# A mixture-of-experts layer: routing on the unnormalized sum, an eleventh weight place, and longer weight runs

**Profiler page.** How to read it: one execution, slowest core, us unless ns; L and a number is a source line. 1 busy time by engine, 2 the same in 40 slices (tenths; PEclk the granted TensorE clock), 3 DMA queues, 4 the chain that set the end, 5 groups by cost and what they waited for, 6 DMA issues and landing times.

```text
span 1094.0 us, 13066 instructions
## 1 busy us (share of the span) xinstructions
PE 1032.1 (94%) x5103; PEld 408.5 (37%) x5103; DVE 224.6 (21%) x634; ACT 151.9 (14%) x378; POOL 20.6 (2%) x49
## 2 busy tenths in 40 slices
PE   6999999999999999999999999999999999999995
PEld 5686644333333333333333333333333333323331
DVE  2344443111111111111111111111121111010113
ACT  2323331100110001111111111111100111000102
POOL 4001000000000000000000000000000000000000
PEclk9999999999999999999999999999999999999998
DMA  9972466999999999999999999999999999999994
GB/s 276 315 304 78 155 226 251 429 429 428 425 429 429 426 429 430 427 429 429 428 428 428 430 426 430 428 427 430 428 427 428 427 428 427 428 428 426 430 426 173
DMA packets 43994, 423.26 MB, mean 387 GB/s; under 512 B 9060, under 2 KB 13208, under 8 KB 19384
## 3 DMA queue, kind: packets, MB, share of 16 engines
q1 hardware_dynamic: 43752, 422.37, 93.0%
q10 hardware_dynamic: 208, 0.39, 0.1%
HBM read 421.70 MB, written 1.05 MB: 386 GB/s over the span
## 4 chain that ended last, share of the span: by engine, by line
PE 67%; DMA 27%; DVE 4%; issue 1%; ACT 0%; SPq 0%; DVEq 0%
DMA ring<-in_w_up_dram 27%; PE ps L988 25%; PE ps L1015 16%; PE ps L1027 4%; PE ps L954 4%; PE ps L778 4%; PE ps L855 3%; PE ps L785 2%; PE ps L971 2%; PE ps L806 1%; DVE work L1405 1%; PE ps L961 1%; DVE work L1425 1%; PE ps L881 1%; PE ps L997 1%
## 5 line engine op out<-in xcount | busy, mean ns | idle before, releaser
L988 PE MATMUL ps<-ring,work 128*64 128x512 f32 x2048 | 452.7, 596 | 16.5 <-DMA ring<-in_w_up_dram 15.7
L988 PEld LDWEIGHTS ps<-ring,work 128*64 128x64 f32 x2048 | 142.5, 137 | 324.2 <-issue 287.2
L1015 PE MATMUL ps<-ring,work 128*64 128x512 f32 x1024 | 226.8, 596 | 21.8 <-DVE work L1425 21.8
L1414 DVE TENSOR_SCALAR work<-ps 128x512 f32<-128x512 f32 x32 | 22.2, 692 | 675.7 <-PE ps L988 675.7
L1015 PEld LDWEIGHTS ps<-ring,work 128*64 128x64 f32 x1024 | 71.1, 137 | 157.0 <-issue 131.5
L685 ACT ACTIVATE work<-work 128x512 f32<-128x512 f32 x32 | 20.2, 632 | 480.9 <-DVE work L1414 480.9
L1027 PE MATMUL ps<-work 64*128 64x512 f32 x256 | 63.6, 615 | 0.7 <-ACT work L697 0.7
L954 PE MATMUL ps<-xs,work 128*64 128x512 f32 x256 | 60.4, 593 | 0.3 <-DVE work L1391 0.3
L697 ACT ACTIVATE work<-ps 128x512 f32<-128x512 f32 x32 | 19.1, 597 | 236.6 <-PE ps L1015 236.6
L778 PE MATMUL ps<-ring 128*128 128x256 f32 x192 | 42.5, 380 | 0.0
L778 PEld LDWEIGHTS ps<-ring 128*128 128x128 f32 x192 | 36.1, 191 | 4.9 <-issue 0.4
(11 more groups left out here) (224 smaller groups left out, 499.2 us busy)
## 6 DMA issues: line engine op xcount, KB each, us to landing
ring<-in_w_up_dram SPq DMA_DIRECT2D x128, 2048.0 KB, 36.6
ring<-in_w_down_dram SPq DMA_DIRECT2D x64, 2048.0 KB, 37.0
ring<-in_w_in_dram SPq DMA_DIRECT2D x8, 1024.0 KB, 9.9
ring<-in_w_out_dram SPq DMA_DIRECT2D x2, 1024.0 KB, 13.0
ring<-in_w_out_dram SPq DMA_DIRECT2D x1, 2048.0 KB, 7.9
ring<-in_w_in_dram SPq DMA_DIRECT2D x2, 768.0 KB, 10.7
xt<-in_x_dram SPq DMA_DIRECT2D x2, 512.0 KB, 3.9
ring<-in_w_in_dram SPq DMA_DIRECT2D x4, 256.0 KB, 8.6
```

Source lines behind the costliest of these rows:

```text
L988: t = pe.matmul(UP[h * 64:h * 64 + 64, a, :], xgT[:, k, :], w[:, j * 2 * F + c * 512:j * 2 * F + (c + 1) * 512], start=False, stop=(k == K ...
L1015: t = pe.matmul(ps[h * 64:(h + 1) * 64, XG, :], aT[:, j, u * 64:u * 64 + 64], w[:, j * D + h * 512:j * D + (h + 1) * 512], start=(u == 0 a ...
L1414: dve.tensor_scalar(t1, up_pairs[:, 0], 7.0, None, ALU.min).then_inc(swi, 1)
```

**Old kernel.**

| what | value |
|---|---|
| median of three executions | 1095.45 us |
| the profiled execution | 1095.82 us, span 1094.0 us |
| TensorE matmul busy | 1032.1 us (94%) |
| VectorE / ScalarE / GpSimd busy | 224.6 / 151.9 / 20.6 us |
| DMA moved | 423.26 MB, mean 387 GB/s |
| chain that ended last | TensorE 67%, DMA 27%, VectorE 4% |
| expert weight loads | 128 of w_up and 64 of w_down, 2048.0 KB each |

**Computes.**

```python
x = x + concat([o_moba, o_nsa], -1) @ w_out          # 256 x 1024
h = rmsnorm(x, ffn_norm_g)                           # x * rsqrt(mean(x*x) + eps) * g
logits = h @ w_router + b_router                     # 256 x 32
top_val, top_idx = top_k(logits, 4)
wts = softmax(top_val)
for each expert e, for its tokens:                   # 32 experts
    u = h @ w_up[e] + b_up[e]                        # 1024 -> 2048: 8 MB of weights
    g, v = min(u[0::2], 7), clip(u[1::2], -7, 7)
    a = g * sigmoid(1.702 * g) * (v + 1)
    y = a @ w_down[e] + b_down[e]                    # 1024 -> 1024: 4 MB of weights
    x[token] += wts[token, e] * y
out = rmsnorm(x, final_norm_g)
```

**Patch.** Routing: the router's gain is multiplied into its weights ahead of time, the logits are taken from the unnormalized sum and multiplied by the reciprocal root afterwards, and the list of expert 0 carries that factor into the gather, which reads the sum itself. Tile 0 is turned, routed and placed between pieces of the last projection, of which the last half is cut in two pieces of 256 columns. The top four are marked by value in place of by index. The scaled copy of x, the attention output, the score buffer and the keys move into one tensor of the size of a place, which takes a unit of expert 1 once, after the projection. From expert 7 (and but for the last one) the weights are loaded in pairs of units, with 32768 contiguous bytes a partition where there were 16384; for that the rows of w_up are spread over partitions by fours, the up product reads its 512 columns as 64 stretches of eight, and the first experts and the last take halves of such runs. At the start VectorE builds the identity, both tiles of x are loaded first, and the first products wait for half of the turned x at a time.

```diff
+        extra = sb("extra", [P, UNIT])
...
-        up_v = w_up.rearrange("o e (u p j) f -> (o e) u p (j f)", p=P, j=2)
-        down_v = w_down.rearrange("o e (u p j) d -> (o e) u p (j d)", p=P, j=4)
+        up_v = w_up.rearrange("o e (u p j) f -> (o e) u p (j f)", p=P, j=4)
+        down_v = w_down.rearrange("o e (p j) d -> (o e) p (j d)", p=P)
...
+            def load_pair(e, i, place, loaded):
+
+                if i < 2:
+                    sp.dma_start(place, up_v[ds(e, 1), i].rearrange("a p f -> p (a f)")).then_inc(loaded, 16)
+                else:
+                    sp.dma_start(place, down_v[ds(e, 1)].rearrange("a p f -> p (a f)")).then_inc(loaded, 16)
...
+            for g in range(EXPERT_UNITS, UNITS + 1):
+                if g == 6:
+                    sp.wait_ge(job_done, job_at["om11"] + 1)
+                elif g < 9:
+                    sp.wait_ge(pv_done, NSLOT)
+                else:
+                    sp.wait_ge(half_done, 5)
+                load_unit(1, g - EXPERT_UNITS, single(g), single_in(g)[0])
+            for g in range(UNITS + 1, SINGLES * EXPERT_UNITS):
+                used(g - UNITS - 1 if g <= 2 * UNITS else g - UNITS)
+                load_unit(g // EXPERT_UNITS, g % EXPERT_UNITS, single(g), single_in(g)[0])
...
+            with sp.Fori(0, (E - 1 - SINGLES) // CYCLE) as m:
+                for r in range(CYCLE):
+                    load_pairs(m * CYCLE + (SINGLES + r), r)
+            for b in range(E - 1 - (E - 1 - SINGLES) % CYCLE, E - 1):
+                load_pairs(b, (b - SINGLES) % CYCLE)
...
             for u in range(EXPERT_UNITS):
-                if u == 0:
-                    sp.wait_ge(job_done, job_at["om11"] + 1)
-                elif u < 3:
-                    sp.wait_ge(pv_done, NSLOT)
-                elif u == 3:
-                    sp.wait_ge(proj_done, NT)
-                else:
-                    sp.wait_ge(up_used, u - 3)
-                load_unit(1, u, ring[:, unit_at(1, u), :], unit_in[unit_at(1, u)])
-            with sp.Fori(0, (E - 2) // CYCLE) as m:
-                for r in range(CYCLE):
-                    load_block(m * CYCLE + (2 + r), (2 + r) % CYCLE, m * CYCLE + (2 + r))
+                g = EXPERT_UNITS * (E - 1) + u
+                used(g - UNITS)
+                load_unit(E - 1, u, single(g), last_in[u])
...
+                            pe.wait_ge(xT_ready, 2 + 2 * (k // 4))
...
+            def gather_tile(n):
+                for h in range(2):
+                    t = pe.matmul(ps[h * 64:(h + 1) * 64, XG, :], pm[:, n, :], xt[:, n, h * 512:(h + 1) * 512],
+                                  start=(n == 0), stop=(n == 1), skip_group_check=True)
+                return t
...
+                        row = w[:, j * 2 * F:(j + 1) * 2 * F].rearrange("k (p h x) -> k p h x", h=2, x=8)
                         for a in range(2):
                             for h in range(2):
-                                c = 2 * h + a
                                 t = pe.matmul(UP[h * 64:h * 64 + 64, a, :], xgT[:, k, :],
-                                              w[:, j * 2 * F + c * 512:j * 2 * F + (c + 1) * 512],
+                                              row[:, a * 64:(a + 1) * 64, h, :],
...
-            pe.wait_ge(router_in, 32)
-            route(0)
-            pe.wait_ge(half_added, 2)
+            project(ps[:, 2, :], 0, 0, 512, 4).then_inc(half_done, 1)
+            project(ps[:, 3, :], 0, 512, 1024, 4).then_inc(half_done, 1)
+            project(ps[:, 4, :], 1, 0, 512, 4).then_inc(half_done, 1)
+            wait_job_read(pe, "om10", "om11")
+            turn_x2(0, range(0, 4), PJ[0], 1, 0)
+            turn_x2(0, range(4, 8), PJ[1], 2, 0)
+            project(ps[:, 5, 0:256], 1, 512, 768, 4).then_inc(half_done, 1)
+            pe.wait_ge(router_in, 33)
+            route(0, range(0, 4), 1)
+            route(0, range(4, 8), 2).then_inc(logits_done, 1)
+            turn_x2(1, range(0, 4), PJ[0], 3, 1)
+            project(ps[:, 6, 0:256], 1, 768, 1024, 4).then_inc(half_done, 1)
+            turn_x2(1, range(4, 6), PJ[1], 4, 2)
+            pe.wait_ge(m_ready, 1)
             pe.wait_ge(const_ready, 7)
+            pe.matmul(ps[:, PLACES[0], 0:E], upper[:], M[:, 0, :], start=True, stop=True).then_inc(pos_done, 1)
+            pe.matmul(ps[:, PLACES[1], 0:E], ones[:], M[:, 0, :], start=True, stop=False)
+            turn_x2(1, range(6, 8), PJ[0], 5, 3)
+            route(1, range(0, 4), 3)
+            route(1, range(4, 6), 4)
+            route(1, range(6, 8), 5).then_inc(logits_done, 1)
             pe.wait_ge(bup_in, 32)
+
+            pe.wait_ge(pm0_ready, 1)
+            gather_tile(0)
+            pe.wait_ge(m_ready, 2)
+            pe.matmul(ps[:, PLACES[1], 0:E], upper[:], M[:, 1, :], start=False, stop=True).then_inc(pos_done, 1)
+            keep_warm(2)
+            pe.wait_ge(pm_ready, 1)
+            gather_tile(1).then_inc(xg_done, 1)
             up_bias(0, False)
-            norm_turn(1)
-            route(1).then_inc(logits_done, 1)
-
-            pe.wait_ge(half_added, 3)
-            keep_warm(9)
-            pe.wait_ge(m_ready, 1)
-            b = ps[:, OUT[1][1], :]
-            pe.matmul(b[:, 0:E], upper[:], M[:, 0, :], start=True, stop=True)
-            pe.matmul(b[:, E:2 * E], ones[:], M[:, 0, :], start=True, stop=False)
-            pe.matmul(b[:, E:2 * E], upper[:], M[:, 1, :], start=False, stop=True).then_inc(pos_done, 1)
-            keep_warm(2)
-            gather(0, first=True)
-            keep_warm(3)
             gather_turn(0)
             keep_warm(3)
-            up(0, False, in_ring(0, 0), biased=True)
+            up(0, False, in_singles(0), biased=True)
...
+            cols, lane = z[:, 0, 0:P], z[:, 1, 0:32]
+            link(dve.memset(cols[:, 0:1], 0.0))
+            for k in range(7):
+                w = 1 << k
+                link(dve.tensor_scalar(cols[:, w:2 * w], cols[:, 0:w], float(w), None, ALU.add))
...
+            def top_of(n):
+
+                dve.wait_ge(logits_done, n + 1)
+                link(dve.scalar_tensor_tensor(out=lg[:, n, 0:E], in0=ps[:, LOGITS[n], 0:E],
+                                              scalar=rstd[:, 2 + n:3 + n], in1=br, op0=ALU.mult, op1=ALU.add))
+                link(dve.max(top[:, n, :], lg[:, n, 0:E]))
+                link(dve.tensor_copy(top4[:, n, 0:TOPK], top[:, n, 0:TOPK]))
+                link(dve.match_replace(out=lgx[:, n, :], in_to_replace=top4[:, n, :], in_values=lg[:, n, :],
+                                       imm_value=TAKEN))
+                dve.tensor_scalar(M[:, n, :], lgx[:, n, 0:E], TAKEN, None, ALU.is_equal).then_inc(m_ready, 1)
...
+            def pick_tile(n, place):
+                return dve.tensor_scalar(pm[:, n, :], iota_t[:, 0:TOK], place(n), rstd[:, 2 + n:3 + n],
+                                         ALU.is_equal, ALU.mult)
...
+            add_piece(0)
+            add_piece(1)
+            mean(2, ((0, 4),))
+            add_piece(2)
+            invert(2)
+            add_piece(3)
             dve.wait_ge(iotas_ready, IOTAS)
-            link(dve.tensor_tensor(lg, ps[:, OUT[1][0], 0:2 * E].rearrange("p (n e) -> p n e", n=2),
...
+            top_of(0)
+            add_piece(4)
+            dve.wait_ge(part_added, 5)
+            dve.tensor_tensor_reduce(dump[1][:, 256:512], xt[:, 1, 768:1024], xt[:, 1, 768:1024], 1.0, 0.0,
+                                     ALU.mult, ALU.add, sq_sum[:, 3, 2:3]).then_inc(squared[1], 1)
+            mean(3, ((0, 6), (1, 3)), 3)
+            place_of(0)
+            pick_tile(0, listed(0)).then_inc(pm0_ready, 1)
+            invert(3)
+            top_of(1)
+            place_of(1)
+            pick_tile(1, listed(0)).then_inc(pm_ready, 1)
```

More of the change, by code:

```diff
@@ L32 @@
 BIG = 1e33
+LOW = -3e38
+TAKEN = 3e38
 EPS = 1e-5
@@ L63, in hybrid_layer @@
     UNITS = 10
+    PAIRS = UNITS // 2
     CYCLE = 5
+    SINGLES = 7
     TAIL = 22
@@ L94, in hybrid_layer, with spot @@
         ps = ctx.enter_context(nc.psum_tensor("ps", [P, 8, 512], F32))
+        def spot(u):
+            return (u + UNITS - 1) % UNITS
         ring = sb("ring", [P, UNITS, UNIT])
[L98 to L104, removed]
+        extra = sb("extra", [P, UNIT])
+        wout_nsa = ring[:, spot(6), :].rearrange("p (k d) -> p k d", k=4)
+        wout_moba = ring[:, spot(9), :].rearrange("p (k d) -> p k d", k=4)
+        mqT, mkT, nqT = (ring[:, spot(7), i * 1024:(i + 1) * 1024].rearrange("p (a q) -> p a q", a=4)
+                         for i in range(3))
+        mv = ring[:, spot(7), 3072:4096].rearrange("p (n d) -> p n d", n=2)
+        xT = ring[:, spot(8), 0:2048].rearrange("p (k q) -> p k q", k=KD)
+        tabs = ring[:, spot(8), 2048:4096].rearrange("p (h q) -> p h q", h=8)
+        gfin = ring[:, spot(5), 0:D]
+        xs = extra[:, 0:2048].rearrange("p (n d) -> p n d", n=NT)
+        oT = extra[:, 0:2048].rearrange("p (k q) -> p k q", q=S)
+        z = extra[:, 2048:3584].rearrange("p (a b) -> p a b", a=4)
```

(225 more changed lines are left out.)

187 lines of the change are left out of this document (71 added, 116 removed).

**Forecast.** The loads were taken to bound the kernel in the expert phase; eleventh place 4.9, routing 4.7, longer runs 2 and head 1 sum to about 12.5 us, hence 1083 us, 8 times in 10 between 1076 and 1090.

**Effect.** New time over old: 0.9895, so faster.

The changed kernel took 1083.8 us (median of four executions, 1082.27 to 1084.41) against 1095.5 us: the ratio is 0.9895, with an interval of 0.9875 to 0.9915. That is 11.7 us less, about 1%. The profiled execution (1082.27 us, span 1080.1) is the fastest of its four, so the two traces differ by 13.9 us, about 2 us more than the medians.

The account below looks back on a forecast made before the run.

Parts of the forecast that it names:

- the eleventh place: Load queue's dry gap before the first refill: one more place lets one more unit load there, 4.9 us.
- the longer runs: Weight loads of 24 experts, 705 us of streaming: counted as 2 us, as the flat rate looks like a ceiling.
- The end is set by the first refill: Expert phase: the end is set by when loads begin to stream without a gap, before at 179.85, and units left.
- Routing: Projection's end to first up product: projection ends 2.5 us later, then 7.5 us follow; product starts about 171.5, 4.7 us earlier.
- the head: Start of the kernel: the shorter head may give 1 us.
- Two units issued at 164 us: Load queue before the first refill: two units issued at 164 fill it for 9.8 us, so the gap closes.
- The tail: After the last unit of w_up is used at 1068.15: a tail of 26 us, which the change leaves alone.
- The strongest way to a slower kernel: Up product reading stretches of eight: a fifth longer, an expert costs TensorE 30.3 us, end about 1161 us; slower 0.06.

**Why the prediction was right.**

The main cause: the loads of the expert weights stream almost without a gap from the first refill to the last unit, and the change issues that refill 5.5 us earlier (174.37 in place of 179.85), with one unit less to load behind it (4.0 us) and a higher rate (431 GB/s in place of 428, 4.4 us). These make 13.9 us, which is what the two traces differ by (1094.0 and 1080.1); the medians differ by 11.7, as the profiled execution of the changed kernel was its fastest. Of 12.5 us forecast, 11.7 were measured, and the 1083 us of the forecast were 1083.8. That the sum came so near is in part luck: the eleventh place was put about 1 us too high and the longer runs 1 to 2.5 us too low.

**The end is set by the first refill, and by the units and the rate behind it.** Right. With twenty idle products put ahead of expert 0, the refill moved by 4.95 us and the span by 4.8, although TensorE, at 27.5 us an expert against 29.2 of the loads (12.58 MB at 431 GB/s), has all it needs for another 500 us. That the loads and not TensorE are the limit is shown by the kernels in which TensorE's own work stayed the same: without the eleventh place 4.0 us more were left behind the refill, and with the weights loaded again in 16 KB runs 4.5 us more. A late start is not caught up: a place that isn't freed keeps the loads standing, and time that the loads lose is lost for good. A busy TensorE in that stretch says nothing about what bounds the kernel.

**The eleventh place, 4.9 us.** Right in kind, somewhat too large: without it, 909.7 and not 905.7 us were left behind the refill, which is 4.0 us (3.6 by the medians). Some of the rest goes with a dip of the rate, about where the place drops out again (it is used once, and the ring is back at ten). Windows of the changed kernel:

```profile
...
222.00:224.00 2.00, 2.00 (x14) 0.49 (x12) 0.00 (x0) 0.23 (x1) 0.00 (x0) 1.00 0.98 418
...
224.00:226.00 2.00, 2.00 (x14) 0.49 (x8) 0.00 (x0) 0.63 (x2) 0.00 (x0) 1.00 0.99 311
...
226.00:228.00 2.00, 2.00 (x12) 0.72 (x10) 0.00 (x0) 0.00 (x0) 0.00 (x0) 1.00 0.97 418
...
```

For 2 us the loads move 311 GB/s, which costs about 0.5 us at 428. Two variants that keep the eleventh place have such a dip too (303 from 224 us, and 295 from 230 us where the refill was 5 us later); the two without it and the kernel before have none. The last 0.4 us stay open.

**Routing 4.7 us and the head 1 us.** The sum, 5.7, was right (5.5); its parts were not. The last 24 matmul records of the projection ahead of the routing begin at 144.66 and not 146.58 (chain that ended last, the changed kernel and then the one before):

```profile
...
144.66 10.50 PE ps L931 x24
...
```

```profile
...
146.58 10.50 PE ps L855 x24
...
```

So in these two traces all that lies ahead brings 1.9 us; in four variants of the changed kernel with the same start, the load behind the attention's last product is issued between 143.88 and 145.31, where the kernel before has 145.81, so 0.5 to 1.9. That leaves 3.6 us for the routing. No run takes the head or the routing back alone, so this split is read from traces and not tested. The projection ends 2.2 us later against its start, as estimated (2.5), but from there to the up product it is 9.0 us and not 7.5. Part of that is ScalarE. The timeline of the changed kernel, from TensorE's last gather (L1020) on:

```profile
...
166.81 1.08 PE L1020 MATMUL ps<-xt,work 128*64 128x512 f32 x4 [0.18 <-DVE work L1485]
...
166.92 0.26 ACT L753 ACTIVATE work<-work 128x64 f32<-128x64 f32 x1 [2.34 <-DVE work L1510]
...
167.20 1.28 ACT L754 ACT_TABLE_LOAD   x1
...
168.60 0.58 ACT L759 ACTIVATE work<-ps 128x512 f32<-128x512 f32 x1
...
```

The exponential of the router's weights, and the table load for the sigmoid behind it (1.28 us), come ahead of the copy of the gathered tokens (L759), which starts at 168.60 although the gather ended at 167.9: 0.7 us. In the kernel before, the same table load ended at 171.93 and the gather at 174.02, so nothing waited for it. The rest of the 1.5 us between 7.5 and 9.0 is not traced to a cause.

**Two units issued at 164 us keep the queue full until the refill.** Nearly: from 170 to 180 us the loads move 315 GB/s in place of 9, so some 2.6 of the 10 us are still idle.

**The longer runs, 2 us, as the rate looked like a ceiling.** This was the step that failed in size: a flat 428 GB/s in every slice was taken for a ceiling, and it was the rate of 16 KB pieces. With 32 KB pieces the rate is 431, which on 302 MB makes 4.9 us; with the long runs taken back the kernel took 1086.9 us, 3.1 more than the changed one, and in the traces 4.5 us more were left behind the refill. With the long runs alone left it took 1091.2 us, 4.2 below the kernel before. The 32 KB packets take 1217.7 ns where two of 16 KB take 1230.7, so the gain is in the packets; an estimated 0.6 us of it goes with the 72 transfers fewer.
**The tail, unchanged.** From the end of the last up product to the end of the kernel it is 21.9 us, before 22.2. The last expert no longer waits for its last unit, though. TensorE's last wait for a load ends at 1023.53, at the second pair of the expert ahead; in the kernel before it ended at 1068.11, and with experts 7 to 30 loaded again by units at 1058.95, each time at the last unit of w_up. So in the changed kernel the loads set the time up to 1023.53, and TensorE's own work the rest; what waiting by pairs costs there was not measured.

**The strongest way to a slower kernel, an up product slowed by stretches of eight.** It did not come about: 13.88 us for 64 records, as with contiguous columns. The Trainium skill, SBUF — State Buffer, section Door 1: The DMA port swizzle, states that consecutive accesses to the same line of 16 bytes run at full bandwidth, from two hits a line on; eight fp32 are two such lines whole, and the trace agrees (13.88 us).

**What to carry to other kernels.**

Where a stream of loads bounds a kernel, look for the stretches in which it stands still, and ask which reader's release ends each: an earlier release is worth its time one for one, even where the engine behind it seems to have time to spare, and one more place filled ahead of the gap is worth nearly one unit's transfer. Check such a claim with a deliberate delay ahead of the release, and subtract the time of the release from the span: what is left should depend on the bytes and the rate alone. The delay does not suffice by itself, as a kernel bound by the delayed engine would move one for one too; change the bytes left or the rate as well. A flat rate may be only that of this transfer's shape, so price longer runs by a run and not by the look of the curve.

**What was not expected of the hardware.**

- The rate of the stream still rose from 428 to 431 GB/s when the contiguous piece of a partition grew from 16 to 32 KB and the transfer from 2 to 4 MB; four kernels with the long pieces have 431, two with the short ones 428. The gain is in the packets: 1217.7 ns for one of 32 KB, 1230.7 for two of 16 KB.
- Half runs, 16 KB out of rows 32 KB apart, as the first experts use them, show no gain: from 200 to 300 us the changed kernel moves 425 GB/s, its dip included, and the kernel before 428; in the two kernels without the eleventh place they are at 428 and 429.
- The up product reads its columns in 64 stretches of 32 bytes at no cost: 595 ns a record, 596 before.
